# A decoder layer on eight cores: the mixer's order changed, and the last product taken in three passes with its scaling on three engines

### What does this kernel compute?

```python
def layer(x, conv_hist, pool_hist, pos0):          # d_model 2048, d_ff 8192
    h = rmsnorm(x, norm_mix_g)
    a, gate, xb = split(h @ w_in, 3)               # 1024 channels each
    u = concat([conv_hist, a * sigmoid(gate)])     # 30 earlier positions
    c = silu(head_layernorm(depthwise_conv31(u) + b_dw, ln_g, ln_b))   # heads of 128 channels
    z = concat([pool_hist, xb])                    # 15 earlier positions
    p = [(mean of the last w of z - xb) @ w_pool[i] for i, w in enumerate((2, 4, 8, 16))] * pool_scale
    x = x + concat([c, p]) @ w_out
    return x + relu(rmsnorm(x, norm_ffn_g) @ w_up) ** 2 @ w_down
y = rmsnorm(layer(x), final_norm_g)                # also returned: last 30 of u, last 15 of z
```

### What does the change do?

Three things are altered; the sums and products computed are the same. First, the order of the mixer: the chunks of `FIRST` and `MAIN` and the narrow products of `MIXED`. Second, GpSimd issues weight loads at most two per chunk once `MAIN` runs, where it issued six at once. Third, the last down group: columns 512 to 1088 go first (512 and 64 wide, row by row), then columns 0 to 384, then 384 to 512. ScalarE multiplies rows by the final gain as it squares them, and the multiply by the reciprocal root is shared by VectorE and GpSimd; y leaves in 12 stores of four rows each where there were 24 of two rows.

```diff
-FIRST = [("g", 0), ("a", 0), ("g", 1), ("a", 1), ("g", 2)]
-MAIN = [("x", 7), ("x", 6), ("cv", 0), ("g", 3), ("ln", 0), ("a", 3), ("cv", 1), ("x", 5), ("ln", 1), ("pm", 3), ("g", 4),
-        ("cv", 2), ("a", 4), ("ln", 2), ("x", 4), ("cv", 3), ("g", 5), ("ln", 3), ("pm", 2), ("a", 5), ("cv", 4), ("g", 6),
-        ("ln", 4), ("a", 6), ("cv", 5), ("x", 3), ("ln", 5), ("g", 7), ("cv", 6), ("a", 7), ("ln", 6), ("x", 2), ("x", 1),
-        ("x", 0), ("cv", 7), ("pm", 1), ("pm", 0), ("ln", 7)]
+LAST_COLS = [(512, 512), (1024, 64), (0, 384), (384, 128)]
+FIRST = [("g", 0), ("g", 1), ("a", 0), ("a", 1), ("g", 2)]
+MAIN = [("x", 7), ("g", 3), ("x", 6), ("cv", 0), ("a", 3), ("ln", 0), ("g", 4), ("cv", 1), ("a", 4), ("ln", 1), ("x", 5),
+        ("cv", 2), ("g", 5), ("ln", 2), ("a", 5), ("cv", 3), ("x", 4), ("ln", 3), ("g", 6), ("pm", 3), ("cv", 4), ("a", 6),
+        ("ln", 4), ("x", 3), ("cv", 5), ("g", 7), ("ln", 5), ("a", 7), ("pm", 2), ("cv", 6), ("x", 2), ("ln", 6), ("x", 1),
+        ("cv", 7), ("x", 0), ("ln", 7), ("pm", 1), ("pm", 0)]
-MIXED = [("a", 2, 0), ("g", 0, 2), ("a", 2, 1), ("a", 0, 2), ("g", 1, 2), ("a", 1, 2), ("g", 2, 2), ("a", 2, 2)]
+MIXED = [("g", 0, 2), ("g", 1, 2), ("a", 0, 2), ("a", 1, 2), ("g", 2, 2), ("a", 2, 2)]
...
-        DN_LAST = [(d, tb) for tb in range(3) for d in range(16)]
-        SS_AFTER = {(1, 1): 0, (7, 2): 1, (15, 2): 2}
+        DN_LAST = [(d, p) for d in range(16) for p in (0, 1)] + [(d, p) for p in (2, 3) for d in range(16)]
+        SS_AFTER = {(2, 2): (0, 1), (6, 3): (2,), (15, 3): (3,)}
...
+        A_DVE, B_DVE, C_DVE = (13, 14, 15), range(7, 16), range(8)
...
+            ready = [[(4, 0), (8, 0), (12, 0), (13, 3)], [(17, 3), (20, 4), (20, 8), (20, 12)],
+                     [(20, 16), (20, 20), (21, 20), (22, 20)]]
+            for (c0, n), counts in zip(((512, 576), (0, 384), (384, 128)), ready):
+                for q in range(4):
+                    eng.wait_ge(s_yp, counts[q][0])
+                    if counts[q][1]:
+                        eng.wait_ge(s_yv, counts[q][1])
+                    src = X1Q[q].rearrange("p (d t) -> p d t", d=4)[:, :, c0:c0 + n]
+                    eng.dma_start(out=y_d[:, 4 * q:4 * q + 4, c0:c0 + n], in_=src).then_inc(s_out, 16)
...
 gpsimd_program:
-            for n in range(6):
-                load_w(NR + n)
-            n = 6
+            n = 1
+            load_w(NR)
+            done_chunks = 6
             for kind, j in MAIN:
                 if kind == "g":
                     for tb in range(3):
                         sig_times_rs(j, tb)
                 if kind in "gax":
-                    load_w(NR + n)
-                    n += 1
+                    done_chunks += 1
+                    for _ in range(2):
+                        if n < done_chunks:
+                            load_w(NR + n)
+                            n += 1
...
+            for c0, n, rows, rs, base in ((512, 576, [d for d in range(16) if d not in A_DVE], 7, 0),
+                                          (0, 384, [d for d in range(16) if d not in B_DVE], 8, 16)):
+                for d in rows:
+                    eng.wait_ge(s_rs, rs)
+                    eng.wait_ge(s_gx, base + d + 1)
+                    eng.tensor_tensor(out=X1[d][:, c0:c0 + n], in0=X1[d][:, c0:c0 + n], in1=RSB[:, c0:c0 + n], op=ALU.mult
+                                      ).then_inc(s_yp, 1)
+            for q in (2, 3):
+                eng.wait_ge(s_rs, 9)
+                eng.wait_ge(s_gx, 32 + 4 * q - 4)
+                rows = X1Q[q].rearrange("p (d t) -> p d t", d=4)[:, :, 384:512]
+                eng.tensor_tensor(out=rows, in0=rows, in1=bc(RSB[:, 384:512], [[0, 4], [1, 128]]), op=ALU.mult).then_inc(s_yp, 1)
...
 tensor_program:
+            slot = weights(5)
+            proj(("a", 2, 0), slot, 0)
             sum_squares(0, 1, ACCA, 34)
+            proj(("a", 2, 1), slot, 1)
             sum_squares(0, 2, ACCA, 34)
-            slot = weights(5)
...
 scalar_program:
+            def last_scales(pieces, c0, n):
+                for k in pieces:
+                    k0, kn = LAST_COLS[k]
+                    b = got(("ss", 2, k))
+                    eng.activation(out=RSB[:, k0:k0 + kn], in_=bank(b, kn), func=AF.Ln, scale=1.0 / D, bias=EPSC
+                                   ).then_inc(s_read["act"], 1)
+                eng.wait_ge(s_read["act"], RANK[("ss", 2, pieces[-1])])
+                eng.activation(out=RSB[:, c0:c0 + n], in_=RSB[:, c0:c0 + n], func=AF.Exp, scale=-0.5).then_inc(s_rs, 1)
+
+            for d, p in DN_LAST:
+                if p > 0:
+                    eng.wait_ge(s_read["dve"], RANK[("dn", 7, d, p)])
+                    square(2, d, p)
+                    if p < 3 or d not in C_DVE:
+                        c0, n = SQ_COLS[2][p]
+                        eng.wait_ge(s_sq, SQ_STEP[(2, d, p)])
+                        eng.activation(out=X1[d][:, c0:c0 + n], in_=X1[d][:, c0:c0 + n], func=AF.Identity, scale=GV[:, 2, d:d + 1]
+                                       ).then_inc(s_gx, 1)
+                if (d, p) == (2, 2):
+                    last_scales((0, 1), 512, 576)
+                if (d, p) == (6, 3):
+                    last_scales((2,), 0, 384)
+            last_scales((3,), 384, 128)
...
 vector_program:
-            for n, (d, tb) in enumerate(DN_LAST):
-                eng.wait_ge(s_read["dve"], RANK[("dn", 6, d, tb)])
-                mix_add(("dn", 7, d, tb), d, tb)
-                if n >= 1:
-                    take_square(2, *DN_LAST[n - 1])
-                if tb == 1 and d >= 4:
-                    scale_out(d - 4, 0)
-                if tb == 2 and d % 4 == 3:
-                    scale_out(12 + d // 4, 0)
-            take_square(2, *DN_LAST[-1])
-            for tb in (1, 2):
-                for d in range(16):
-                    scale_out(d, tb)
+            def scale_out(d, p):
+                c0, n = SQ_COLS[2][p]
+                eng.wait_ge(s_rs, RSI[(2, p)])
+                if p < 3:
+                    eng.wait_ge(s_gx, 16 * (p - 1) + d + 1)
+                    eng.tensor_tensor(out=X1[d][:, c0:c0 + n], in0=X1[d][:, c0:c0 + n], in1=RSB[:, c0:c0 + n], op=ALU.mult
+                                      ).then_inc(s_yv, 1)
+                else:
+                    eng.wait_ge(s_read["dve"], RANK[("dn", 7, d, p)])
+                    eng.scalar_tensor_tensor(out=X1[d][:, c0:c0 + n], in0=X1[d][:, c0:c0 + n], scalar=GV[:, 2, d:d + 1],
+                                             in1=RSB[:, c0:c0 + n], op0=ALU.mult, op1=ALU.mult).then_inc(s_yv, 1)
+            held = None
+            for d, p in DN_LAST:
+                eng.wait_ge(s_read["dve"], RANK[("dn", 6, d, 2)])
+                mix_add(("dn", 7, d, p), d, p, LAST_COLS)
+                if p > 0:
+                    if held is not None:
+                        take_square(2, *held)
+                    held = (d, p)
+                if p == 2 and d in (7, 10, 13):
+                    scale_out(13 + (d - 7) // 3, 1)
+            take_square(2, *held)
+            for p, rows in ((2, B_DVE), (3, C_DVE)):
+                for d in rows:
+                    scale_out(d, p)
```

More of the change, by code:

```diff
@@ L175, in build @@
             unit((kind, j, 1), "dve")
+        unit(("a", 2, 0), "dve")
         unit(("ss", 0, 1), "act")
+        unit(("a", 2, 1), "dve")
         unit(("ss", 0, 2), "act")
@@ L208, in build @@
             else:
[L209 to L212, removed]
+                for d, p in DN_LAST:
+                    unit(("dn", g, d, p), "dve")
+                    for k in SS_AFTER.get((d, p), ()):
+                        unit(("ss", 2, k), "act")
         def done(name):
@@ L221, in build @@
             LAST += [done(("up", g, f, 2)) for f in range(8)]
-            LAST += [done(("dn", g, 2 * i + 1, 2)) for i in range(8)]
+            LAST += [done(("dn", g, 2 * i + 1, 2 if g < 7 else 3)) for i in range(8)]
         BLK_WO, BLK_UP = 24, 40
@@ L228, in build @@
                 RSI[(k, tb)] = 3 * k + tb + 1
+        RSI.update({(2, 0): 7, (2, 1): 7, (2, 2): 8, (2, 3): 9})
         s_unit = sem("unit_done")
@@ L249, in build @@
         s_h2, s_at = sem("h2_ready"), sem("at_done")
-        s_y, s_out, s_copy = sem("y_ready"), sem("y_out"), sem("hist_out")
+        s_gx, s_yv, s_yp = sem("g_times_x"), sem("y_ready_dve"), sem("y_ready_pool")
+        s_out, s_copy = sem("y_out"), sem("hist_out")
+        A_DVE, B_DVE, C_DVE = (13, 14, 15), range(7, 16), range(8)
         def sync_program():
@@ L404, in sum_squares @@
             def sum_squares(k, tb, src, steps):
-                c0, n = (TBK if k else TB)[tb]
+                c0, n = (TB, TBK, LAST_COLS)[k][tb]
                 b = begin(("ss", k, tb))
@@ L535, in down @@
                 def down(d, tb):
-                    c0, n = TBK[tb]
+                    c0, n = (TBK if g < 7 else LAST_COLS)[tb]
                     slot = weights(BLK_UP + 16 * g + 8 + d // 2)
                     if d == 0:
```

(43 more changed lines are left out.)

### What does the profiler show before the change?

The page is one execution under the profiler, slowest core; times in us unless marked ns, Lnnn a source line. Parts: engine busy times, 40 slices in busy tenths (PEclk is TensorE's granted clock), DMA queues, the critical chain, the costliest instruction groups (busy, mean ns, idle before and its releaser), DMA issues.

```text
span 1388.0 us, 23962 instructions; the slowest of 8 cores (1380.0 to 1388.0 us)
## 1 busy us (share of the span) xinstructions
PE 1307.4 (94%) x8791; PEld 640.5 (46%) x8946; DVE 548.9 (40%) x1017; ACT 317.4 (23%) x592; POOL 118.9 (9%) x211
## 2 busy tenths in 40 slices
PE   4969899999999999999999999999999999999992
PEld 1434344444444444444444444444444444444441
DVE  3673565634441242233134224323412422331488
ACT  4605564554432100200110110020011002002232
POOL 1221111100000000000000000000000000000000
PEclk9989999999999999999999999999999999999996
DMA  8978567677439444444444444444444444444115
GB/s 193 226 160 157 96 117 146 128 221 145 77 59 171 72 67 76 76 65 73 76 71 68 76 73 67 75 76 68 71 76 73 67 75 77 66 73 76 31 48 211
DMA packets 43392, 135.99 MB, mean 98 GB/s; under 512 B 8288, under 2 KB 10464, under 8 KB 42720
## 3 DMA queue, kind: packets, MB, share of 16 engines
q0 software_dynamic: 25488, 89.73, 40.0%
q1 hardware_dynamic: 17792, 44.73, 11.0%
HBM read 201.37 MB, written 12.11 MB: 154 GB/s over the span
## 4 chain that ended last, share of the span: by engine, by line
PE 86%; issue 3%; SPq 3%; DMA 3%; DVE 2%; ACT 1%; POOL 0%; DVEq 0%; ACTq 0%; POOLq 0%
PE psum L532 34%; PE psum L543 33%; PE psum L503 9%; PE psum L401 6%; SPq L282 3%; PE psum L458 2%; DMA arena<-arena 2%; PE psum L435 1%; DMA arena<-xs 1%; DVE arena L734 0%; DVE arena L938 0%; POOL arena L341 0%; PE psum L482 0%; DVE arena L818 0%; PE psum L408 0%
## 5 line engine op out<-in xcount | busy, mean ns | idle before, releaser
L543 PE MATMUL psum<-arena 128*128 128x512 bf16 (+1 forms) x3011 | 471.1, 316 | 5.2 <-DVE arena L900 1.4
L532 PE MATMUL psum<-arena 128*128 128x512 bf16 (+1 forms) x3015 | 470.4, 316 | 3.0
L543 PEld LDWEIGHTS psum<-arena 128*128 128x128 bf16 x3072 | 231.2, 98 | 245.1 <-issue 3.5
L900 DVE TENSOR_TENSOR arena<-psum,arena 128x512 f32<-128x512 f32 (+1 forms) x432 | 220.4, 533 | 313.2 <-PE psum L543 257.2
L532 PEld LDWEIGHTS psum<-arena 128*128 128x128 bf16 x3072 | 230.9, 98 | 242.3 <-issue 1.1
L711 ACT ACTIVATE arena<-arena 128x512 bf16<-128x512 f32 (+1 forms) x192 | 90.0, 499 | 792.1 <-DVE arena L926 792.1
L926 DVE SCALAR_TENSOR_TENSOR arena<-psum,arena 128x512 f32<-128x512 f32 (+1 forms) x192 | 97.2, 533 | 372.8 <-PE psum L532 367.5
L401 PE MATMUL psum<-arena 128*128 128x512 bf16 (+1 forms) x1043 | 166.6, 319 | 3.5 <-DVE arena L775 2.1
L401 PEld LDWEIGHTS psum<-arena 128*128 128x128 bf16 x1056 | 83.6, 98 | 85.8 <-issue 8.8
L503 PE MATMUL psum<-arena 128*128 128x512 bf16 (+1 forms) x754 | 120.3, 320 | 1.1 <-ACT arena L679 0.4
L503 PEld LDWEIGHTS psum<-arena 128*128 128x128 bf16 x768 | 58.3, 99 | 63.2 <-issue 4.4
(11 more groups left out here) (56 smaller groups left out, 385.5 us busy)
## 6 DMA issues: line engine op xcount, KB each, us to landing
arena<-w_up POOLq DMA_DIRECT2D x64, 512.0 KB, 5.2
arena<-w_down POOLq DMA_DIRECT2D x64, 512.0 KB, 5.2
arena<-arena SPq DMA_DIRECT2D x128, 100.0 KB, 3.5
arena<-w_in POOLq DMA_DIRECT2D x24, 512.0 KB, 9.5
arena<-xr SPq DMA_DIRECT2D x4, 2176.0 KB, 12.1
arena<-xs SPq DMA_DIRECT2D x16, 512.0 KB, 11.8
arena<-w_out POOLq DMA_DIRECT2D x16, 512.0 KB, 6.4
y<-arena SPq DMA_DIRECT2D x16, 512.0 KB, 3.1
```

Of the source, the lines that this page charges most:

```text
L532: ins = eng.matmul(bank(b, n), W16[slot][:, c, :], H2T[:, c, c0:c0 + n], start=(c == 0), stop=(c == 15))
L543: ins = eng.matmul(bank(b, n), lhs, AT[:, f, c0:c0 + n], start=(f == 0), stop=(f == 7))
L900: eng.tensor_tensor(out=X1[d][:, c0:c0 + n], in0=bank(b, n), in1=X1[d][:, c0:c0 + n], op=ALU.add).then_inc(s_read["dve"], 1)
```

### How long did it take before?

| | |
|---|---|
| time, median of 3 runs | 1387.55 us (1387.15 to 1389.41) |
| profiled execution | 1389.08 us, span 1388.0 us (cores 1380.0 to 1388.0) |
| TensorE matmul, busy | 1307.4 us, 94% of the span |
| VectorE, ScalarE, GpSimd, busy | 548.9, 317.4, 118.9 us |
| chain that ended last | TensorE 86%, issue 3%, SyncE's queue 3%, DMA 3%, VectorE 2% |
| up and down products (lines 532, 543) in the chain | 34% and 33% |

### What did the forecast say?

TensorE was taken to bound the kernel, so only its idle and slow-clock time could go: 14 us in the mixer plus 14 us at the end, 28 us in all, giving likeliest 1360 us, range 1351 to 1371.

### Did it help?

Slower: a run takes 0.77% more time than it did.

The changed kernel takes 1399.01 us (median) against 1387.55 us: a ratio of 1.0077 (95% interval 1.0059 to 1.0095), slower by 0.8%.

What follows compares the result with a forecast made beforehand.

Steps and rivals of the forecast that it cites:

- TensorE bounds the kernel, so only its idle and slow-clock time can be gained: Whole kernel: TensorE's work is unchanged, so the gain can only be its idle time and time below full clock; 28 us.
- the two stretches that were named: The mixer and the very end of the kernel, each forecast to gain 14 us.
- 14 us go at the end; GpSimd takes 13 of 16 scalings of 576 columns: Last 48 us: of TensorE's 25.6 us idle, 14 go and 11 to 12 stay, GpSimd sharing the scalings.
- The sum of the end: After the 384-column pass: 8 us for 128 columns, scalings of about 5 and 2.4 us, a 3 us store.
- Some 15 of the mixer's 20.7 us of waits go, 4 come back: Mixer: TensorE's 12.8 us waiting for copies and 7.9 for pooling shrink by 15; 4 return as convolutions follow closely.
- the pooling product's wait of 6.6 us: Mixer: a pooling product that waited 6.6 us for pooling was to come many chunks later.
- the two waits that the change shuts: Mixer: TensorE's waits for the copies (9.6 us before the first convolution) and for pooling (6.6 us at one product).
- the 3 us counted: Mixer, 90 to 150 us: granted clock 0.87 loses 5.5 us; with the holes shut, 3 us come back.
- Six weight loads no longer start at once beside those copies: Mixer: the copies spreading a channel block over four row groups are freed of six simultaneous loads; part of the 15 us.
- the row of 7.9 us for the pooling products: Mixer: TensorE waits 7.9 us for pooling to finish ahead of a pooling product, counted within the 20.7 us.
- the 14 forecast: Mixer: total gain of 14 us, from 15 us of waits removed, 4 coming back and 3 of clock.
- The strongest way to the other side: VectorE and GpSimd slow one another in the 384-column pass, gate order starves convolutions: 30 us back, 1390 us; slower 0.02.

### Why was the prediction wrong?

I forecast 1360 us, faster; the kernel takes 1399.01 us against 1387.55, slower. The main causes are two, each shown by a run. GpSimd's multiplies of rows in SBUF hold up VectorE's adds of rows in SBUF: without them the stretch from the last up product to the end takes 80.0 us instead of 93.3 (88.2 before the change), and with them moved to VectorE 91.3 to 91.9. And the new order of the mixer's last five entries puts the last two pooling products behind the last head norm, so that they wait for banks that VectorE and ScalarE empty late: with the old order of those five put back, and the rest of the change kept, the kernel takes 1387.42 us.

- **"TensorE bounds the kernel, so only its idle and slow-clock time can be gained": right as a frame.** The seven groups in the middle take 886.2 us in both kernels, and all of the loss lies in the two stretches that were named.

- **"14 us go at the end; GpSimd takes 13 of 16 scalings of 576 columns": wrong, by the step that took VectorE's durations as they were with GpSimd idle.** The forecast had the multiplies that GpSimd takes come off VectorE's time and nothing added to what is left. The rows of before could not show otherwise: GpSimd was idle in the last 48 us there. In the changed kernel the adds that read two SBUF rows went from 0.55 to 1.30 us (384 columns) and from 0.29 to 0.88 (128 columns) as soon as GpSimd multiplied, multiplies of 576 columns on VectorE from 0.75 to 1.96, while the adds that read PSUM stayed at 0.55. The two engines ran in turn: 13 GpSimd multiplies took 22.0 us, 1.69 each, and just 13 of VectorE's instructions with two SBUF rows were slow in that time, at the same pace (adds began 1.69 us apart). With GpSimd's multiplies left out the adds came back to 549 and 289 ns. With all of them moved to VectorE, nothing left out, the stretch was 91.3 to 91.9 us, shorter than with GpSimd's help; the rival reading, that GpSimd did relieve VectorE and the loss lay elsewhere, asked for 14 us more. Even so the new end stayed 3.1 us behind the old one: what follows VectorE's last add takes 21.4 us there, 17.4 before the change.
  The Trainium skill, "SBUF — State Buffer", section "Who interferes with whom", states that a VectorE instruction with two SBUF inputs contends with a GpSimd instruction that reads SBUF, and that one with at most one SBUF input does not, outside the modes that use both ports; its section "SBUF: two separate sides" calls the shared pair an exclusive lock for a whole instruction. The trace agrees on each: 1.30 against 0.55 us, 0.55 unchanged for the PSUM adds, and one slow VectorE instruction per multiply, which fits a lock but shows none by itself.

- **The sum of the end was short by 6 us even without that.** 88.2 less 14 is 74.2; with GpSimd's multiplies left out 80.0 were measured. The 128-column pass took 11.7 us (from 1360.15 to 1371.9) where I counted 8, because each of VectorE's steps waited for ScalarE's square (3.3 us of such waits in its row); and from VectorE's last multiply to the end it was 5.9 us where I counted 3 for the store (3.6 before the change); no run tells why the four-row stores take longer.

- **"Some 15 of the mixer's 20.7 us of waits go, 4 come back": the removals came, the returns were far more than 4.** TensorE's waits from 60 to 300 us were 24.6 us before; the forecast leaves some 14, and 27.2 were measured. The first convolution no longer waits, with a chunk more ahead of it, and the pooling product's wait of 6.6 us is gone from its place. But a narrow product ahead of the first convolution now waits 4.4 us for VectorE (one there waited 2.1 before); the second convolution waits 5.0 us for its copies; the third waits 3.0 us, put down to VectorE, which had itself stood from 143.62 to 146.62 us for a late load of the conv history; and the fifth waits 2.6 us. I had looked at the two waits that the change shuts and counted one kind of return, the copies. The clock gave back 2.2 of the 3 us counted: over 90 to 150 us it rose from 0.87 to 0.94, which leaves 3.3 us lost of 5.5.

- **"Six weight loads no longer start at once beside those copies": they did, one convolution later.** GpSimd waited 13.39 us for ScalarE ahead of its multiplies for the gate chunk that the new order moves forward, and then issued the six within 3.8 us (101.24 to 105.02 on the slowest core, and alike on every other). The copies for the second convolution were issued from 107.43 on, and from 60 to 160 us a copy took 8.5 us at the median from issue to landing, where it took 3.3 before the change. A history load issued among the six held VectorE for 5.93 us; such holds come to 4.6 to 10.0 us a core, and before the change there were none. That these loads cause the waits of the second and third convolution is read from the order of events; no run moves the loads alone.

- **The step that failed in the mixer is the end, which the sum did not contain at all.** I read the row of 7.9 us for the pooling products as a wait for pooling that moves away. The instruction that ends it is VectorE's centring of the head norm just ahead: the pooling product needs that norm's banks, and the centring stands behind VectorE's pooling. The new order puts two pooling products behind the last head norm, and the wait is back, 3.60 us. Nor did I ask what their own banks wait for when they come last. ScalarE empties them in program order, behind the statistics of the last head norm with two table loads: another 5.56 us. Together TensorE waited 9.2 us between the last head norm and the first output product, and the granted clock over 275 to 300 us fell from 0.86 to 0.75. With the old order of the last five entries put back the waits were 2.5 us, the clock 1.00, the first up load came 11.9 us earlier on the slowest core, and the kernel took 10.4 to 11.6 us less. The mixer's other changes thus gained 5 to 8 us against before, about half of the 14 forecast.

- **The strongest way to the other side had been named**, VectorE and GpSimd slowing one another in the 384-column pass, but with 30 us asked of it and of the gates together it got a chance of 0.02. Its first half held: GpSimd's multiplies cost 13.3 us. Its second half held in part, by the waits of the second and third convolution, but without those of the last five entries (some 12 us on the slowest core) the mixer would still have gained.

Left open: why four cores (1, 2, 5 and 7) reach the up product some 7 us later than the other four in the changed kernel's profile. It is not of the change: in the kernel before, four cores (0, 3, 5 and 6) reach it at 409.7 to 413.6 us and the others at 405.5 to 408.2, and in each of the six profiles one core of every pair (0 and 1, 2 and 3, 4 and 5, 6 and 7) is 3 to 10 us later than the other, not always the same one. No run was made for it.

### What carries over to other kernels?

Before work is handed to GpSimd, ask whether VectorE at that time reads two operands from SBUF. Where it did here, each multiply on GpSimd made one VectorE instruction 0.6 to 1.2 us longer, and the help was worth less than nothing; ScalarE's multiplies and VectorE's adds with an operand in PSUM were not touched. When a stage's order is turned round, follow each PSUM bank to the engine that empties it and read what stands ahead of that in its queue: a product that needs the bank is late by everything in front of that. When an order is changed to pace an engine's transfers, look at what the engine waits for just before them: a queue held up once lets them all go together. A gain read off two waits is a bound until the waits that the new neighbours make are counted as well, at the stage's end above all.

### What did the runs show of the hardware?

- A VectorE add of 128 x 384 f32 with both rows in SBUF took 0.55 us alone and 1.30 us beside GpSimd's multiplies of 576 columns, which came at 1.69 us each; with one operand in PSUM it took 0.55 us either way. Beside 13 multiplies 13 such VectorE instructions were slow, beside 7 multiplies 7: the engines took turns by whole instructions.
- VectorE with 28 more multiplies finished 1.5 to 2 us sooner than with GpSimd doing them beside it (in 22 instructions).
- ScalarE's multiplies of SBUF rows beside VectorE's adds left these at 549 ns (384 columns).
- From VectorE's last multiply to the end of the span, with the last stores of 256 KB, it took 5.3 us (1392.1 to 1397.4) in the changed kernel and 5.9 with GpSimd's multiplies left out.
- The 100 KB copies for the convolutions took 3.3 us at the median from issue to landing before the change and 8.5 after it, in the stretch from 60 to 160 us.
